# Four modulation tiles moved from before the samples' state product to after the last sample product

### Which function is being tuned?

```python
mod = (jax.nn.silu(c) @ p['w_ada'] + p['b_ada'])[:, None, :]
sh_a, sc_a, g_a, sh_c, sc_c, g_c = jnp.split(mod, 6, axis=-1)
...
def step(S, inp):
    r_t, d_t, k_t, v_t, kk_t, a_t = inp
    sa = jnp.einsum('bhij,bhj->bhi', S, -kk_t)
    S = (S * d_t[:, :, None, :] + sa[..., None] * (kk_t * a_t)[:, :, None, :]
         + v_t[..., None] * k_t[:, :, None, :])
    return S, jnp.einsum('bhij,bhj->bhi', S, r_t)
...
y_mix = jnp.concatenate([y_a, y_b], axis=-1).astype(x.dtype) @ p['w_out']
x = x + g_a * y_mix
...
mod = (jax.nn.silu(c) @ P['w_ada_final'] + P['b_ada_final'])[:, None, :]
shift, scale = jnp.split(mod, 2, axis=-1)
y = rmsnorm(x, P['norm_final_g']) * (1.0 + scale) + shift
```

### What does the change do?

One `ada_more(4)` is taken out in front of the state product, and the one behind the last sample product becomes `ada_more(8)`, in PE's stream and in ACT's. The amount of work, the tiles and their order in the ring are the same.

```diff
@@ PE
             pe.wait_ge(S("masked_ready"), MASKS + 2)
             times_s(0, mk_s, Ti_s).then_inc(S("x_sum"), 1)
-            ada_more(4)
             pe.wait_ge(S("wkv_landed"), 16)
             pe.wait_ge(S("armz_a"), 1)
             pe.wait_ge(S("x_sum"), X_SUMS + 2)
...
             mm.then_inc(S("yt_sum"), 1)
-            ada_more(4)
+            ada_more(8)
             pe.wait_ge(S("tok_done"), GRAMS + 3)
```

### What did one profiled run look like?

One profiled execution on the slowest core, in us unless ns is written; L12 is line 12 of the kernel. 1 busy time (PEld: TensorE's weight loads), 2 busy tenths in 40 slices (PEclk: granted clock), 3 DMA queues, 4 the chain that ended last, 5 costly groups with the idle time before them and its releaser, 6 DMA issues.

```text
span 2669.1 us, 56826 instructions
## 1 busy us (share of the span) xinstructions
PE 2543.1 (95%) x23437; PEld 2347.2 (88%) x23437; DVE 1368.0 (51%) x2443; ACT 1083.5 (41%) x1752; POOL 1634.2 (61%) x844
## 2 busy tenths in 40 slices
PE   5899999989979999999999999999989999999997
PEld 3799999657757999999999999999978888888887
DVE  0450355773226455995574010010178777687777
ACT  1333433341213434444433333333445554555555
POOL 0366677012225776888655777777668777777763
PEclk9899999889988999999999999999999999999999
DMA  9987845577864444444555654754589998999884
GB/s 374 394 288 267 277 167 169 181 278 252 256 224 161 159 172 133 166 157 171 181 184 185 239 203 157 252 200 163 192 294 327 316 379 311 318 367 327 310 304 130
DMA packets 213561, 639.92 MB, mean 240 GB/s; under 512 B 16520, under 2 KB 26264, under 8 KB 183832
## 3 DMA queue, kind: packets, MB, share of 16 engines
q1 hardware_dynamic: 176712, 514.54, 55.7%
q0 software_dynamic: 27472, 97.56, 9.9%
q10 hardware_dynamic: 9216, 25.53, 2.4%
HBM read 605.61 MB, written 31.97 MB: 239 GB/s over the span
## 4 chain that ended last, share of the span: by engine, by line
PE 69%; POOL 9%; issue 9%; DMA 7%; DVE 5%; ACT 1%; POOLq 0%; SPq 0%; DVEq 0%; ACTq 0%
PE bank L929 68%; POOL ring_lo L806 8%; DMA kept<-in_peer_v 3%; DMA kept<-in_w_ada 3%; DVE ring_lo L2782 2%; DVE act_hl L2779 1%; DVE staged L2844 1%; ACT hi_peer L1686 0%; PE bank L932 0%; POOL staged L905 0%; DMA staged<-in_w_ada 0%; DVE staged L2366 0%; DMA staged<-late_acts,staged 0%; POOL ring_lo L813 0%; DVE staged L2390 0%
## 5 line engine op out<-in xcount | busy, mean ns | idle before, releaser
L1686 ACT ACTIVATE hi_peer<-kept 128x1024 fp32r<-128x1024 f32 x544 | 559.3, 1054 | 906.6 <-PE bank L929 758.8
L806 POOL TENSOR_TENSOR ring_lo<-kept,hi_peer 128x1024 fp32r<-128x1024 f32 x288 | 718.7, 2519 | 271.4 <-ACT hi_peer L1686 271.4
L929 PE MATMUL bank<-h_hi,ring_lo 128*128 128x288 f32 x2848 | 838.5, 294 | 0.0
L929 PE MATMUL bank<-act_hl,hi_peer 128*128 128x416 f32 x2048 | 625.6, 370 | 13.9 <-DVE staged L2844 6.4
L929 PE MATMUL bank<-h_hi,hi_peer 128*128 128x288 f32 x2048 | 608.6, 297 | 2.8 <-POOL ring_lo L806 2.6
L929 PE MATMUL bank<-h_lo,hi_peer 128*128 128x288 f32 x2048 | 604.2, 295 | 0.0
L929 PEld LDWEIGHTS bank<-h_hi,ring_lo 128*128 128x128 f32 x2848 | 537.3, 189 | 0.0
L929 PE MATMUL bank<-act_hl,ring_lo 128*128 128x208 f32 x2048 | 528.6, 258 | 0.0
L929 PEld LDWEIGHTS bank<-act_hl,hi_peer 128*128 128x128 f32 x2048 | 385.0, 188 | 53.9 <-issue 40.6
L929 PE MATMUL bank<-staged 64*64 64x64 f32 (+13 forms) x6760 | 385.5, 296 | 31.4 <-issue 19.3
L929 PEld LDWEIGHTS bank<-act_hl,ring_lo 128*128 128x128 f32 x2048 | 391.8, 191 | 0.0
(11 more groups left out here) (261 smaller groups left out, 3107.3 us busy)
## 6 DMA issues: line engine op xcount, KB each, us to landing
kept<-in_peer_u SPq DMA_DIRECT2D x128, 1024.0 KB
kept<-in_peer_v SPq DMA_DIRECT2D x128, 1024.0 KB
kept<-in_w_ada SPq DMA_DIRECT2D x64, 1024.0 KB
kept<-in_w_in SPq DMA_DIRECT2D x50, 1024.0 KB
staged<-in_w_ada SPq DMA_DIRECT2D x32, 1024.0 KB
kept<-in_w_adaf SPq DMA_DIRECT2D x32, 1024.0 KB
kept<-in_w_out SPq DMA_DIRECT2D x16, 1024.0 KB
kept<-in_w_q SPq DMA_DIRECT2D x16, 1024.0 KB
```

Source lines behind the costliest of these rows:

```text
L806: pool.tensor_tensor(ring_lo[:, n % RING_SLOTS, cols], ring[n % RING_SLOTS][:, cols], hi_slot(n)[:, cols].bitcast(F32), ALU.subtract).then ...
L929: return pe.matmul(out, lhsT, rhs, start=start, stop=stop)
L1686: return act.activation(out, in_, ACT.Copy)
```

### How long did it take before?

| | us |
|---|---|
| timed runs | 2671.74, 2678.37, 2676.53 (median 2676.53) |
| profiled execution, span | 2669.1 |
| PE busy in it | 2543.1 (95%) |
| ACT busy | 1083.5 (41%) |
| DVE busy | 1368.0 (51%) |
| POOL busy | 1634.2 (61%) |
| chain that ended last | PE 69%, POOL 9%, issue 9%, DMA 7%, DVE 5% |

### Faster or slower?

About level: a run takes 0.22% more time than it did.

The changed kernel took 2683.31 us (median of 16 runs, 2674.36 to 2687.89) beside 2678.53 us of the kernel before on the same chip (16 runs): a ratio of 1.0022, with a 95% interval of 1.0012 to 1.0032. That is 5.9 us more (3.2 to 8.6). The ratio compares the runs in pairs; the two medians alone differ by 4.8 us.

What follows compares the result with a forecast made beforehand. PE was taken to set the pace where the change acts. The 7.2 us won in front become a loss of 2.5 us, the clock adds 2 us, in sum 4.5 us: 2681 us, range 2672 to 2691.

Steps and rivals of the forecast that it cites:

- The gain in front: Ahead of the state product: moving four tiles away brings the samples' products forward by about 10.5 - 3.3 = 7.2 us.
- that gap probably stays wherever the stream stands: In the front tiles: the 3.27 us gap inside a tile remains after the move, so it is not won.
- reading of the gaps as PE's instruction supply: Front tiles and state product: gaps of 3.27 and 5.04 us are PE's own instruction supply, not waits for data.
- The tiles behind: Behind the last sample product: the eighth tile ends 14.9 us after the first begins, at 797.2 instead of 794.7.
- The analogy: Last four of the eight tiles: fetched like the output-projection tiles, whose transfers end some 13.6 us after the tiles began.
- The clock: Tiles behind the last product: waiting for data, they raise PE's clock from 0.50 to 1.00 later, adding 2 us.
- The way to the other side: Head norms: clock stays at half, giving with the transfers' loss about 2688 us; chance of slower by over 0.3%: 0.29.

### Why was the prediction right, and which of its terms were off?

The forecast was 2681 us, a loss of 4.5 us within 0.3%, and the measurement 2683.31 us, a loss of 5.9 us (3.2 to 8.6). The mechanism was the one forecast: the products come earlier, the last tiles come too late, and the second outweighs the first.

**The main cause: the last four tiles of 1 MB are fetched too late.** The ring holds four tiles. With eight modulation tiles in a row, the last four can be asked for only while the first four are used, and PE then waits for them. In the kernel before, they were asked for between 764.7 and 769.4 us and ran under the sample products. Four measurements show it. In the changed kernel the last four tiles wait 2.64, 1.58, 0.78 and 0.76 us for their transfer. With those transfers cut to 64 KB and everything else as changed, the eight tiles took 8.5 us instead of 17.9, and the kernel was 4.5 us faster than before (0.8 to 8.6) instead of slower. With the old order of products and only those transfers held back, it became 9.1 us slower (4.8 to 13.4). And with two tiles moved instead of four, the two that came late still waited 1.59 and 2.00 us.

**The gain in front was 8.9 us, not 7.2.** The prediction took the time of the front tiles out of the products, and kept a gap of 3.27 us. Over three profiles before and two after, the stretch from the mask product to the last sample product fell from 30.4 to 21.6 us. The step that failed is "that gap probably stays wherever the stream stands". The gaps do not keep their size: those of the whole stretch summed to 12.7, 11.8 and 12.2 us before, and to 9.2 and 8.6 us after. The largest, inside the state product, was 5.04, 4.46 and 5.12 us in three profiles of the kernel before, where the ring was filling beside it, and 1.99 us with the transfers held back. In the changed kernel no gap of these products was above 2.27 us. The prediction's reading of the gaps as PE's instruction supply agrees with the trace's transfers: in the kernel before, PE stopped at 771.41 us, an instruction packet of 16,384 bytes started only at 774.11, and PE went on at 776.45; with the transfers held back such a packet started at 772.29, PE stopped at 772.94 and went on at 774.93. No record ties a packet to a gap; it is the times that agree.

The Trainium skill, "Runtime: NRT & Kernel Launch", section "Instruction fetch mechanics", says that instructions are refilled in blocks of 16 KiB while the engine runs and that the cost of crossing a block is mostly hidden. The packets of 16,384 bytes agree with the first half. The gaps do not agree with the second: in this stage of the changed kernel the five that follow such a packet sum to 8.61 us (1.83, 2.27, 1.48, 1.33 and 1.70).

**The tiles behind cost 12.5 us more, not 9.7.** The prediction put the end of the eighth tile 14.9 us after the first began: 13.6 us until the last transfer ends, read from the way the output projection's tiles had been fetched before, and 1.3 us for the tile. It was 18.2 and 17.6 us. The analogy held, but both sizes were too small. In the kernel before, most of those bytes had moved by 803 us, but the last part of the fourth tile landed at 805.1, so 15.6 us after the first tile began, and 15.7 and 15.2 us in the two other profiles. After the change the last modulation tile landed 16.3 and 15.7 us after the first began. And the eighth tile took 1.94 us and not 1.3, since PE was back at its low clock.

**The clock cost about 2 us, but in another way.** The prediction added 2 us because tiles that wait for data would raise the clock later. In both kernels it rose to 1.00 already within the first four tiles behind the last product, at 792.7 us before and 796.6 us after. What cost time is that in the changed kernel it then fell back: it was 0.50 again from 803.4 us on, among the waiting tiles (1.00 is 2.4 GHz, 0.50 is 1.2 GHz). So the new states took 3.3 and 2.4 us instead of 1.9, in the mean 0.9 us more. The eighth tile took 1.94 us where the fifth, at clock 1.00, took 1.07; these 0.9 us stand in the 12.5 us above. The sixth and seventh tile took 1.94 us too, but PE waited 0.78 and 0.76 us for data behind them, so that cost nothing. With the transfers cut short, the clock in the new states was 1.00 and they took 1.9 us. So the low clock is a consequence of the waits. The Trainium skill, "TensorE: Matmul & The Clock Gate", section "HAM oscillation — how this bites in real kernels", describes waits for transfers between short bursts of products that put PE back to the low clock. The trace agrees in kind, with a fall from 1.00 to 0.50 behind waits of 2.64 and 1.58 us, though the waits in its example are longer.

**The way to the other side did not open.** It held that the clock would stay at half through the head norms and the kernel would take 2688 us. The clock was 1.00 again from 813.65 to 827.2 us, so the condition did not come about. From the turn of the samples' output to the first product with the inverse it was 16.05 us in every profile of before and after. What half clock would cost there is not shown.

The sum was nearer than its terms: -8.9 + 12.5 + 0.9 = +4.5 us, where the prediction had -7.2 + 9.7 + 2.0. Gain and loss were both put too low, and that the errors nearly cancelled is luck.

### What carries over to other kernels?

Work strewn into a thin stretch of the stream does two things: it takes time there, and by using up ring slots it starts the next transfers under that stretch. Before such work is pushed together, count the tiles against the slots: those beyond the ring's depth wait for a transfer that nothing covers. Even two tiles too many took 5.6 and 7.0 us from request to use, and PE waited 1.59 and 2.00 us for them. If they must be pushed together, slots of their own for their transfers, or a request under the thin stretch, should remove the wait; neither was tried here.

### What was unexpected of the hardware?

PE's gaps of over 0.5 us in this stage, in streams of many small products, end 2.2 to 2.9 us after an instruction packet of 16,384 bytes starts, over eight profiles. With the DMA engines nearly idle, the packet starts shortly before PE runs out: in the changed kernel at 771.82, 775.45 and 779.26 us, where PE stopped at 772.59, 775.91 and 780.44. In the kernel before, with other transfers moving 342 GB/s and the DMA engines full (1.01), it started at 774.11 us, 2.7 us after PE had stopped, and a gap of some 2 us became one of 5. The same came out in the two other profiles of it: 2.0 and 2.7 us after PE had stopped, beside 406 and 340 GB/s. So weights fetched ahead can delay an engine's instructions. They don't in every case: in one of these profiles a packet came 1.0 us before PE stopped, beside 380 GB/s, and what makes the difference is not shown.

The start of this stage scatters by some 13 us between executions with the same code ahead of it (757.2 to 770.4 us over eight profiles), more than the whole effect of the change. A single pair of profiles compared from the start of the program would have put 13 us down to the change; the stage had to be measured from a product inside it.
